# Query panels of a decoder trunk: from full fp32 products to three fp32r products of high and low parts

### What does this kernel compute?

```python
D_MODEL = 1024
HEAD_DIM = 64
ATT_HEADS = D_MODEL // HEAD_DIM
KV_HEADS = 4
...
def sq_relu_mlp(h, w_up, w_down):
    return jnp.square(jax.nn.relu(h @ w_up)) @ w_down
...
def qkv_proj(h, w_qkv, b_qkv, pos):
    B, S, _ = h.shape
    qkv = h @ w_qkv + b_qkv
    nq, nk = ATT_HEADS * HEAD_DIM, KV_HEADS * HEAD_DIM
    q = qkv[..., :nq].reshape(B, S, ATT_HEADS, HEAD_DIM)
    k = qkv[..., nq:nq + nk].reshape(B, S, KV_HEADS, HEAD_DIM)
    v = qkv[..., nq + nk:].reshape(B, S, KV_HEADS, HEAD_DIM)
    return rope_partial(q, pos), rope_partial(k, pos), v

def swa_prompt(h, w_qkv, b_qkv, w_o, sink):
    ...
    q, k, v = qkv_proj(h, w_qkv, b_qkv, pos)
    ...
    scores = jnp.einsum('bnqkgd,bnskd->bnkgqs', qb, kw,
                        preferred_element_type=jnp.float32) * (HEAD_DIM ** -0.5)
    ...
    o = jnp.einsum('bnkgqs,bnskd->bnqkgd', probs, vw).reshape(B, S, ATT_HEADS * HEAD_DIM)
    return o @ w_o, k[:, S - w_keep:], v[:, S - w_keep:]
```

### Which lines change?

The query panels join `FAST`: their weights are split into high and low parts as those of the panels before them, and TensorE makes, for each of the eight blocks of a panel, three fp32r products with 130 columns of `HH` and `HL` (the split activations that the key and value panels use already) in place of one full fp32 product with 130 columns of `H`. The ring slot of a query pair is free again when its low weights are made, and not when its products are done.

```diff
--- before.py
+++ after.py
@@ -2331,7 +2331,7 @@
     SPLITS = 4
     WEIGHTS_AT = (0, 1, 3, 5)
 
-    FAST = [u for u, (kind, _) in enumerate(PANELS) if kind in ("o0", "u0", "d0", "k", "v")]
+    FAST = [u for u, (kind, _) in enumerate(PANELS) if kind in ("o0", "u0", "d0", "k", "v", "q")]
     SIDE = {UNIT_AT[what]: range(UNIT_AT[what], UNIT_AT[what] + n) for what, n in ((("o0", 0), 2), (("u0", 0), 2), (("k", 0), 4))}
     assert FAST == list(range(len(FAST))) and len(FAST) % 2 == 0
     adds, relus, projs = {}, {}, {}
@@ -2483,12 +2483,12 @@
                     pe.wait_ge(s_x1, 4)
                 elif kind == "d0":
                     pe.wait_ge(s_alo, DB + relus["u0", m // DB * DB + k])
-                elif kind in ("u0", "k", "v"):
+                elif kind in ("u0", "k", "v", "q"):
                     pe.wait_ge(s_hlo, DB * (kind != "u0") + k + 1)
                 elif kind[0] == "d":
                     pe.wait_ge(s_relu, relus["u" + kind[1], m // DB * DB + k])
                 else:
-                    i = {"u0": 0, "k": 1, "v": 1, "q": 1, "u1": 2}[kind]
+                    i = {"u0": 0, "u1": 2}[kind]
                     pe.wait_ge(s_h, i * DB + k + 1)
                     pe.wait_ge(s_hs, 3 * i + 3)
 
@@ -2510,12 +2510,12 @@
                 for k in range(DB):
                     for u in us:
                         kind, m = PANELS[u]
-                        xH, xL = (HH, HL) if kind in ("u0", "k", "v") else (AH, AL)
-                        out, t = acc[u % 4][:, 0:TN], u % SPLITS
+                        xH, xL = (HH, HL) if kind in ("u0", "k", "v", "q") else (AH, AL)
+                        out, t, c = acc[u % 4][:, 0:width(kind)], u % SPLITS, cols_of(kind)
                         ready(kind, m, k)
-                        pe.matmul(out, wH[:, t, k, :], xL[:, k, :], start=(k == 0), stop=False)
-                        pe.matmul(out, wH[:, t, k, :], xH[:, k, :], start=False, stop=False)
-                        ins = pe.matmul(out, wL[:, t, k, :], xH[:, k, :], start=False, stop=(k == DB - 1))
+                        pe.matmul(out, wH[:, t, k, :], xL[:, k, c], start=(k == 0), stop=False)
+                        pe.matmul(out, wH[:, t, k, :], xH[:, k, c], start=False, stop=False)
+                        ins = pe.matmul(out, wL[:, t, k, :], xH[:, k, c], start=False, stop=(k == DB - 1))
                         if k == DB - 1:
                             ins.then_inc(s_done, 1)
```

### What did one profiled run look like?

The page is one execution under the profiler, slowest core; times in us unless marked ns, Lnnn a source line. Parts: engine busy times, 40 slices in busy tenths (PEclk is TensorE's granted clock), DMA queues, the critical chain, the costliest instruction groups (busy, mean ns, idle before and its releaser), DMA issues. The chain is left out here.

```text
span 1184.7 us, 23450 instructions; the slowest of 8 cores (1163.2 to 1184.7 us)
## 1 busy us (share of the span) xinstructions
PE 964.7 (81%) x9852; PEld 870.7 (73%) x9852; DVE 615.3 (52%) x1085; ACT 471.9 (40%) x825; POOL 117.4 (10%) x110
## 2 busy tenths in 40 slices
PE   4578889997969669367578758999999976699997
PEld 3275689986969668245467757998989876489996
DVE  2755848879199833116245676555545534322222
ACT  4347867676123333113233345544434432420001
POOL 0351112111212210000001320000000000000000
PEclk9787999998989877688889978999999988899998
DMA  9951789997967786889987456676788424069873
GB/s 290 242 179 73 249 241 254 245 249 195 259 203 211 216 233 154 218 247 249 284 184 189 174 195 256 254 275 242 277 274 294 143 71 142 3 220 293 269 271 119
DMA packets 205268, 255.88 MB, mean 216 GB/s; under 512 B 101712, under 2 KB 166916, under 8 KB 198382
## 3 DMA queue, kind: packets, MB, share of 16 engines
q1 hardware_dynamic: 192972, 202.90, 56.7%
q10 hardware_dynamic: 8082, 30.46, 8.1%
q0 software_dynamic: 4112, 21.04, 5.4%
HBM read 207.15 MB, written 47.48 MB: 215 GB/s over the span
## 5 line engine op out<-in xcount | busy, mean ns | idle before, releaser
L1372 PE MATMUL kvr_acc<-hxH,kvr_wH 128*128 128x344 f32 x312 | 103.7, 332 | 4.8 <-ACT kvr_work L1419 3.4
L2685 ACT ACTIVATE t_wH<-c_panels 128x1024 fp32r<-128x1024 f32 x76 | 79.7, 1050 | 53.9 <-PE t_acc L2518 52.5
L2516 PE MATMUL t_acc<-t_AL,t_wH 128*128 128x258 f32 x320 | 94.1, 294 | 8.2 <-DVE t_wL L2847 6.0
L1373 PE MATMUL kvr_acc<-hxL,kvr_wH 128*128 128x344 f32 x312 | 100.4, 322 | 0.0
L1374 PE MATMUL kvr_acc<-hxH,kvr_wL 128*128 128x344 f32 x312 | 100.4, 322 | 0.0
L2516 PE MATMUL t_acc<-t_HL,t_wH 128*128 128x258 f32 x288 | 85.0, 295 | 11.0 <-DVE t_HL L2879 11.0
L2847 DVE TENSOR_TENSOR t_wL<-c_panels,t_wH 128x1024 fp32r<-128x1024 f32 x76 | 92.7, 1220 | 0.9 <-ACT t_wH L2685 0.9
L2517 PE MATMUL t_acc<-t_AH,t_wH 128*128 128x258 f32 x320 | 91.8, 287 | 0.0
L2518 PE MATMUL t_acc<-t_AH,t_wL 128*128 128x258 f32 x320 | 91.7, 287 | 0.0
L2517 PE MATMUL t_acc<-t_HH,t_wH 128*128 128x258 f32 x288 | 84.6, 294 | 0.0
L2518 PE MATMUL t_acc<-t_HH,t_wL 128*128 128x258 f32 x288 | 84.5, 293 | 0.0
(11 more groups left out here) (438 smaller groups left out, 2253.4 us busy)
## 6 DMA issues: line engine op xcount, KB each, us to landing
c_panels<-in_tail_panels SPq DMA_DIRECT2D x78, 1024.0 KB, 6.1
t_ada_ring<-in_ada_w SPq DMA_DIRECT2D x24, 1024.0 KB, 8.2
c_panels<-in_ada_w ACTq DMA_DIRECT2D x16, 1024.0 KB, 12.1
kvrb_hx<-hx_saved ACTq DMA_DIRECT2D x16, 516.5 KB, 6.1
ada_ring<-in_ada_w SPq DMA_DIRECT2D x8, 1024.0 KB, 14.9
scr_BK<-kvr_work SPq DMA_DIRECT2D x32, 256.0 KB, 5.6
hx_saved<-hx SPq DMA_DIRECT2D x8, 516.5 KB, 3.5
scr_A<-lora_oa POOLq DMA_DIRECT2D x8, 516.0 KB, 3.6
```

What stands on the lines that cost most here:

```text
L1372: pe.matmul(out, wH[:, s, b, :], net.HH[:, b, t], start=(b == 0), stop=False)
L1373: pe.matmul(out, wH[:, s, b, :], net.HL[:, b, t], start=False, stop=False)
L2516: pe.matmul(out, wH[:, t, k, :], xL[:, k, :], start=(k == 0), stop=False)
L2685: act.activation(wH[:, t], ring[:, r, u % 2], ACT.Copy).then_inc(s_whi, 1)
```

### What were the times without the change?

| | before |
|---|---|
| time, median of 3 runs | 1191.12 us (1190.22 to 1192.16) |
| the profiled execution | 1186.48 us, span 1184.7 us on core 3 |
| spans of the eight cores | 1163.2 to 1184.7 us |
| TensorE matmul busy | 964.7 us, 81% |
| VectorE, ScalarE busy | 615.3 us (52%), 471.9 us (40%) |
| `unit`, activations H (q and u1): L2534 | 640 records, 78.9 us, mean 289 ns |
| `split_units`, activations HH and HL: L2516 to L2518 | 288 records each, 254.1 us together, mean 294 ns |
| `high_weights` L2685 / `low_weights` L2847 | 76 of each, mean 1050 ns / 1220 ns |
| stretch 972 to 1012 us: TensorE busy, granted clock | 28.66 of 40.00 us, 0.87 |

### What did the forecast say?

TensorE was taken as the limit in the query panels. Dearer products (6.9 us) and a new wait for the first split (1.8) made 8.7 us, 1191.1 + 8.7 = 1199.8 us, range 1195 to 1222.

### What happened to the run time?

Change in run time: +1.2%.

| | before | changed |
|---|---|---|
| time, median | 1191.64 us (1190.22 to 1192.71, 4 runs) | 1205.35 us (1197.33 to 1210.39, 4 runs) |
| ratio | 1 | 1.0123, 95% interval 1.0085 to 1.0161 |
| spans of the cores in the profiled execution | 1163.2 to 1184.7 us | 1188.2 to 1201.2 us |
| mean granted clock of each core | 0.895 to 0.912 | 0.884 to 0.895 |

The changed kernel is 13.7 us slower. In two further comparisons with the kernel before it was 13.4 us (1.0107, 1.0090 to 1.0124) and 13.7 us slower (1.0119, 1.0077 to 1.0161). Times are medians over all executions of a kernel, while ratios and their intervals leave out the executions in which one die ran at a lower clock, so that a ratio can differ a little from the quotient of the medians.

A forecast was written before the change was run, and what follows sets the result against it.

The forecast's parts named there:

- Short products are not priced by columns: Query panels on TensorE: 130-column fp32r products lie under a floor of some 0.110 us each, not the 0.054 of their columns.
- Three products and not one: 6.9 us: Query panels on TensorE: 192 fp32r products at 0.110 us take 21.1 us against 14.2 for 64 full ones, 6.9 more.
- The first split can't begin before the first key panel is done: 1.8 us: First query panel: its split waits for a weight slot, so its products start near 975.2 and not 973.36, 1.8 us later.
- The later splits: Query panels after the first: ScalarE about 1.45 us a panel and VectorE 1.22 fit under a TensorE panel of 2.64.
- Both terms go straight to the end: Rotation and scores follow the last query, so 6.9 and 1.8 us add fully to the kernel's time: 8.7 us.
- That a narrow fp32r product costs as much as a full fp32 one: Rival, query panels: 222 ns a product, three cost 666, 28.4 us more, 30.2 with the wait, so 1221; chance a third.
- That it costs 0.066 us, so that the change is neutral: Rival, query panels: 192 products take 12.7 us, 1.5 less, wait starts hidden, time 1190; faster 0.05, same 0.08.

### Why was the prediction right, and what it missed?

**What made the kernel slower.** The main cause is the third product. A 130-column fp32r product costs 0.112 us, and three take the place of one full fp32 product that cost 2 x 0.111 us. With the new products alone, and no split of the query weights, the stretch from the first copy of a key panel out of the accumulators (the first key copy) to the first masked score grew from 26.96 to 34.00 us; with two fp32r products a block and not three it was 26.98. This stretch holds all the query panels. Two smaller causes add to it: the new wait for the first split, 1.6 us of the stretch when it was tried alone, and a loss of TensorE clock behind the idle gap of that wait. With the gap filled by products that nobody reads the kernel was 8.8 us slower than before, with the gap open 13.7, on the same chip: 4.9 us hang on TensorE standing still (6.6 by the ratios of 1.0063 and 1.0119).

**"Short products are not priced by columns."** This step of the forecast decided the direction, and it held. It was read from two products of 256 and 8 columns that repeat every 0.23 us, which leaves 0.11 for the 8. The change's products measured 0.112 at 130 columns, and again 0.11 at 194, so there is a floor under narrow fp32r products. The predicted 21.1 us for 192 products measured 192 x 0.112 = 21.5. That the floor is the load of the weights is the reading that fits; the runs show the floor, not its inside. The Trainium skill, "TensorE: Matmul & The Clock Gate", section "LDWEIGHTS (loading the stationary operand)", says that a load's time goes with the columns of the weights and not with the contraction: by its formula 128 of them take 107 ns (an estimate from that page). The measured 0.112 us lies close to it.

**"Three products and not one: 6.9 us."** With the new products and no split the stretch grew by 7.0 us.

**"The first split can't begin before the first key panel is done: 1.8 us."** The weights of the first query panel need a slot that the key panel holds. TensorE stood from 975.07 to 976.92, 1.85 us. The chain was as forecast: key copy, high part, low part. The later splits did hide under the panels of 2.68 us.

**"Both terms go straight to the end."** The forecast put 6.9 and 1.8 us together, 8.7, and nothing else. With the gap filled, which keeps both and takes the loss of clock away, the kernel was 8.8 us slower by the medians, 7.5 (4.2 to 10.8) by the ratio and 7.0 in the mean over the cores. The runs agree with the sum, though the interval is wide.

**The step that was missing.** The forecast priced the gap by its length. On some cores of the changed kernel the stretch took 1.85 us for the gap and then 5.9 us more, as the granted clock went to 0.50, the lower of the two levels (1.2 and 2.4 GHz), for about 10 us while the query products ran: 41.1 us in place of 35.2. Of the 5.9 us, 4.9 had come by the last query copy. It struck 2, 3 and 5 of 8 cores in three profiles of the changed kernel and none of eight with the gap filled, where all took 34.9 to 35.9. It takes two things together. The products alone, without the gap, struck none (33.8 to 34.2 us). The gap alone struck none either: with the query weights split and waited for, but multiplied as full fp32 products, TensorE was idle for the same 1.69 us on every core, and the stretch took 27.8 to 29.1 us. Why the clock falls behind the gap where fp32r products of 130 columns follow, and not where full fp32 ones do, is open. The time of the kernel is that of the slowest of eight cores, so a loss that strikes some of them can show nearly whole. This is the term that the sum of 1199.8 us lacks.

The measured 1205.35 us lies 5.6 us above the forecast and still inside its range of 1195 to 1222. That is luck in part: the range reached so far up for another reason, that a narrow product might cost twice as much, and not for a loss of clock.

Which cores it strikes goes with how the clock stood before. All cores fall to 0.50 once before the keys, in the pause of the preceding normalisation. In all ten cores that were struck that earlier spell was shorter: it ended about 9 us ahead of the first key copy, in the others 7.6. With the gap filled only two cores had the short spell, and neither was struck; four had it with the split alone, and three with the products alone, and none was struck. So the profiles show the effect of the filler on two cores, and the whole times (1195.92 and 1200.82 us) carry the rest. The Trainium skill, same page, section "HAM oscillation — how this bites in real kernels", describes pauses between runs of matmuls after which the next matmuls run at half rate. The traces agree with the half rate (0.50); here the fall came some 2 us behind the end of the gap, with TensorE busy again.

**The rivals.** That a narrow fp32r product costs as much as a full fp32 one (0.222 us, 1221 us in all) was given a third; the trace shows 0.112. That it costs 0.066 us, so that the change is neutral, is ruled out by the same measurement. The forecast of 1190 us for it also took the wait as hidden under work. TensorE stood still for 1.85 us in that wait, so that even at 0.066 us a product (1.5 us saved) nothing would have been gained.

**What stays open.** In the first profile of the changed kernel the time from the scores to the end was 190.3 us in the mean at a clock of 0.85, and 182.7 us at 0.90 in that of the kernel before; both ran in part at 0.81 there. The changed kernel's two later profiles, without such rows, showed 182.3 and 182.5 us at 0.89 and 0.90, so most of the 190.3 was not the change. But with two products a block, and with the split alone, the same part took 179.6 us each at 0.92, with three products and no split 180.4, with the gap filled 181.1. So some 2 to 3 us of clock may be lost behind the scores too. It fits that the mean over the cores' spans grew by 12.5 and 14.0 us in those two comparisons, and the stretch by 10.5 and 11.8. It isn't shown, as the kernel before was profiled in the first comparison only.

### What carries over to other kernels?

Before a product is split into three fp32r ones, look at its columns: an fp32r product took 0.12 us at 258 columns and 0.112 at 194 and at 130, so narrower ones get no cheaper, and at 130 columns three cost one and a half times the full fp32 product (0.222 us). Look also at what the split waits for where the fast part is extended by one more group: if its slots come free only when the last group ends, the first one opens a gap. Price such a gap on TensorE by more than its length, since it can cost the clock of what follows; if it can't be closed, products that nobody reads may be worth putting in it (1195.92 against 1200.82 us here).

### What did the runs show of the hardware?

The fall of the clock behind a gap of 1.85 us was not expected: on those cores alone whose earlier spell at 0.50 had ended about 9 us ahead of the first key copy, and worth 5.9 us, three times the gap. The same gap before full fp32 products brought none, and before fp32r products of 194 columns one of 3 us on one of two such cores.

A third value of the clock appears between the two levels. In the last MLP of the changed kernel's first profile, core 0, in steps of 2 us:

```profile
1070.00:1072.00 2.00, 2.00 (x21) 2.00 (x20) 0.29 (x1) 0.32 (x2) 0.00 (x0) 1.00 0.00 0
...
1076.00:1078.00 2.00, 2.00 (x17) 2.00 (x17) 0.20 (x2) 0.28 (x1) 0.00 (x0) 0.81 0.78 248
1078.00:1080.00 2.00, 2.00 (x17) 2.00 (x17) 0.23 (x1) 0.24 (x1) 0.00 (x0) 0.81 0.85 274
```

TensorE is wholly busy in all three, and 17 records fall in 2 us at 0.81 where 21 did at 1.00. The Trainium skill, "TensorE: Matmul & The Clock Gate", section "Seeing it yourself", states a current limit of 13/16 (0.81) that takes a whole die when several of its cores run dense matmuls. The value agrees. That dense work is enough to bring it, the runs here do not bear out: in steps of 10 us this stage lay between 0.73 and 1.00 in that profile, and in a later profile of the same kernel it stood at 1.00 for 110 us on end, with TensorE as busy.
